# One PSUM pair instead of two in the early expert blocks, a store moved ahead of the first load, and a rolled main loop

## The edit

The alternation of PSUM pairs in the eleven early blocks is shifted by one, so that the last of them uses banks 0, 1. The four gate blocks and the block behind them all use banks 0, 1, and the matmuls of each wait for the GELU of the block just before instead of the one before that. GpSimd stores the last early block before it waits for the gate matrix's stores and issues the first loads of `Ain` and `Gb`, instead of behind them. TensorE's main loop becomes a loop of four rounds with four steps each; in the first step of a round the first product waits for the whole of the previous block's output instead of three quarters of it.

```diff
--- before.py
+++ after.py
@@ -574,11 +574,11 @@
                     pool.dma_start(gdram[bass.ds(it * 2 + e, 1)].rearrange("c i j t -> i (c j t)"),
                                    gst[:, e].rearrange("p j t -> p (j t)")).then_inc(g_st[e], 16)
                     a_store(it * 2 + (CHOICE + e))
+            for b in range(CHOICE + GATES, AHEAD):
+                a_store(b)
             for e in range(2):
                 pool.wait_ge(g_st[e], 32)
             expert_in(0, 0)
-            for b in range(CHOICE + GATES, AHEAD):
-                a_store(b)
             with pool.Fori(0, MAIN // 2) as it:
                 for e in range(2):
                     expert_in(it * 2 + (e + 1), (e + 1) % 2)
@@ -848,7 +848,7 @@
 
             for b in range(CHOICE):
                 splits(n0 + b * TC, TC)
-                gelu(b, n0 + b * TC + TC, 2 * ((b + 1) % 2))
+                gelu(b, n0 + b * TC + TC, 2 * (b % 2))
 
             act.wait_ge(gate_in, 1)
             SC.activation(sel[:, 2], sel[:, 2], ACT.Exp).then_inc(gate_exp, 1)
@@ -866,8 +866,7 @@
                                 ps[:, 4 + g % 2].rearrange("p (k j) -> p j k", k=GT4)).then_inc(g_out[g % 2], 1)
                         if g % 2:
                             split(n0 + (CHOICE + e) * TC + SPL + g // 2, it * (2 * TC))
-                    gelu(it * 2 + (CHOICE + e), it * (2 * TC) + (n0 + (CHOICE + e + 1) * TC),
-                         2 * ((CHOICE + e + 1) % 2))
+                    gelu(it * 2 + (CHOICE + e), it * (2 * TC) + (n0 + (CHOICE + e + 1) * TC))
             for b in range(CHOICE + GATES, AHEAD):
                 splits(n0 + b * TC, TC)
                 gelu(b, n0 + b * TC + TC)
@@ -2296,7 +2295,7 @@
             for b in range(CHOICE):
                 if b >= 2:
                     pe.wait_ge(a_ok, b * 2 - 2)
-                u_block(n0 + b * TC, 0, 2 * ((b + 1) % 2))
+                u_block(n0 + b * TC, 0, 2 * (b % 2))
 
             pe.wait_ge(sel_ok, 1)
             pe.wait_ge(sub_ok, 8)
@@ -2317,10 +2316,9 @@
                         mm.then_inc(g_ps[b], 1)
                         if b:
                             if g == 1:
-                                pe.wait_ge(a_ok, it * 4 + 2 * (CHOICE + e - 1))
+                                pe.wait_ge(a_ok, it * 4 + 2 * (CHOICE + e))
                             j = g // 2
-                            tile(n0 + (CHOICE + e) * TC + j, it * (2 * TC), xh, xl, SL * j,
-                                 2 * ((CHOICE + e + 1) % 2), j == 0, j == TC - 1)
+                            tile(n0 + (CHOICE + e) * TC + j, it * (2 * TC), xh, xl, SL * j, 0, j == 0, j == TC - 1)
 
 
             n0 = BASE["peer"] + AHEAD * TC
@@ -2342,30 +2340,28 @@
                                            Ain[:, q, t, k * P:(k + 1) * P], ident)
                 mm.then_inc(a_T, 1)
 
-            def v_block(v, q, n, off=0):
+            def v_block(v, q, n, off=0, first=False):
                 pe.wait_ge(pl_ok, v + 1)
                 for c in range(4):
-                    if c >= 2 or not isinstance(v, int) or v:
-                        pe.wait_ge(v_out, v * 8 + (2 * c - 2))
+                    pe.wait_ge(v_out, v * 8 + max(2 * c - 2, 0 if first else -2))
                     for j in range(TL):
                         tile(n + TL * c + j, off, Ph[:, q], Pl[:, q], SL * j, 4 + 2 * (c % 2), j == 0, j == TL - 1)
 
             for b in range(CHOICE + GATES, AHEAD):
-                pe.wait_ge(a_ok, 2 * b - 2)
+                pe.wait_ge(a_ok, 2 * b)
                 u_block(n0 - (AHEAD - b) * TC)
             for b in range(2):
                 pe.wait_ge(g_out[b], 32)
             a_turn(0, 0, 16)
-            for rr in range(MAIN // 4):
+            with pe.Fori(0, MAIN // 4) as rr:
                 for i in range(4):
-                    v = 4 * rr + i
-                    n = n0 + 16 * v
-                    pe.wait_ge(a_ok, 2 * (AHEAD + v))
-                    u_block(n)
-                    if i == 0 and rr:
+                    n, off, v = n0 + 16 * i, rr * 64, rr * 4 + i
+                    pe.wait_ge(a_ok, rr * 8 + 2 * (AHEAD + i))
+                    u_block(n, off)
+                    if i == 0:
                         pe.wait_ge(mod_col, rr)
-                    a_turn(v + 1, (v + 1) % 2, 16 * ((v + 1) // 2 + 1))
-                    v_block(v, v % 2, n + 8)
+                    a_turn(v + 1, (i + 1) % 2, rr * 32 + 16 * ((i + 1) // 2 + 1))
+                    v_block(v, i % 2, n + 8, off, first=i == 0)
 
                 pe.wait_ge(mod_used, rr * KD + KD)
                 pe.wait_ge(gated, rr * 8 + 10)
```

## The computation

```python
s, i = lax.top_k(sub, PEER_TOPK)                      # scores against the keys
...
gate = jax.nn.softmax(top_s, axis=-1).astype(h.dtype)
...
    u = jnp.take(peer_u, i_blk, axis=0)
    a = jax.nn.gelu(jnp.einsum("td,thkd->thk", x_blk, u)) * g_blk
    v = jnp.take(peer_v, i_blk, axis=0)
    return jnp.einsum("thk,thkd->td", a, v)
```

## Where the time went without the edit

| what | before |
|---|---|
| time, median of 3 runs | 3869.87 us (3867.95 to 3870.99) |
| the profiled execution, its own time | 3867.95 us |
| its span | 3866.4 us |
| granted clock of TensorE, mean | 0.976 |
| TensorE busy | 3718.5 us, 96% |
| VectorE busy | 2687.5 us, 70% |
| ScalarE busy | 1798.8 us, 47% |
| GpSimd busy | 143.7 us, 4% |
| DMA | 825.73 MB, mean 214 GB/s |
| chain that ended last | TensorE 91%, VectorE 4%, ScalarE 3%, issue 2% |

### One profiled run, no edit

One profiled execution on the slowest core, in us unless ns is written; L12 is line 12 of the kernel. 1 busy time (PEld: TensorE's weight loads), 2 busy tenths in 40 slices (PEclk: granted clock), 3 DMA queues, 4 the chain that ended last, 5 costly groups with the idle time before them and its releaser, 6 DMA issues.

```text
span 3866.4 us, 50619 instructions
## 1 busy us (share of the span) xinstructions
PE 3718.5 (96%) x17238; PEld 3078.3 (80%) x17238; DVE 2687.5 (70%) x3498; ACT 1798.8 (47%) x2135; POOL 143.7 (4%) x208
## 2 busy tenths in 40 slices
PE   8999998999989999999999997999999889999998
PEld 6877776888778888888888886877778778888886
DVE  5655554548979687777778887688886555656667
ACT  5444343444445444444444444555654444545543
POOL 3000000000000000000000000010000000000000
PEclk9999988999999999999999998999999989999999
DMA  7865432546656988887887775454445545555553
GB/s 260 290 220 174 142 103 80 186 161 216 201 181 238 378 297 327 289 330 286 320 303 271 270 277 196 153 170 159 149 155 194 174 141 185 185 190 185 194 185 125
DMA packets 208585, 825.73 MB, mean 214 GB/s; under 512 B 23636, under 2 KB 24148, under 8 KB 194872
## 3 DMA queue, kind: packets, MB, share of 16 engines
q1 hardware_dynamic: 175832, 638.15, 48.7%
q10 hardware_dynamic: 14400, 102.77, 7.0%
q0 software_dynamic: 18208, 82.84, 5.8%
HBM read 785.39 MB, written 38.27 MB: 213 GB/s over the span
## 4 chain that ended last, share of the span: by engine, by line
PE 91%; DVE 4%; ACT 3%; issue 2%; DMA 0%; POOL 0%; DVEq 0%; SPq 0%; ACTq 0%
PE ps L2049 27%; PE ps L2051 27%; PE ps L2050 27%; PE ps L2315 2%; ACT hi L652 1%; DVE lo L1167 1%; PE ps L2178 1%; PE ps L2448 1%; PE ps L2341 1%; PE ps L2436 1%; PE ps L2460 1%; PE ps L2461 1%; PE ps L2462 1%; PE ps L2082 1%; PE ps L2565 0%
## 5 line engine op out<-in xcount | busy, mean ns | idle before, releaser
L1167 DVE TENSOR_TENSOR lo<-raw,hi 128x1024 fp32r<-128x1024 f32 x1217 | 1486.0, 1225 | 1015.3 <-ACT hi L652 1011.8
L652 ACT CAST hi<-raw 128x1024 fp32r<-128x1024 f32 x1217 | 1282.0, 1055 | 1867.9 <-PE ps L2051 1814.2
L2049 PE MATMUL ps<-hi,xh 128*128 128x512 f32 x2880 | 1139.2, 396 | 12.8 <-DVE lo L1167 9.0
L2051 PE MATMUL ps<-hi,xl 128*128 128x512 f32 x2880 | 1125.9, 391 | 0.0
L2050 PE MATMUL ps<-lo,xh 128*128 128x512 f32 x2880 | 1125.0, 391 | 0.0
L2049 PEld LDWEIGHTS ps<-hi,xh 128*128 128x128 f32 x2880 | 544.1, 189 | 131.9 <-issue 11.2
L2051 PEld LDWEIGHTS ps<-hi,xl 128*128 128x128 f32 x2880 | 543.0, 189 | 114.3
L2050 PEld LDWEIGHTS ps<-lo,xh 128*128 128x128 f32 x2880 | 544.0, 189 | 110.6
L2049 PE MATMUL ps<-hi,Ph 128*128 128x512 f32 x1024 | 401.8, 392 | 0.0
L2051 PE MATMUL ps<-hi,Pl 128*128 128x512 f32 x1024 | 399.1, 390 | 0.0
L2050 PE MATMUL ps<-lo,Ph 128*128 128x512 f32 x1024 | 398.9, 390 | 0.0
(11 more groups left out here) (426 smaller groups left out, 3669.8 us busy)
## 6 DMA issues: line engine op xcount, KB each, us to landing
raw<-in_peer_u SPq DMA_DIRECT2D x256, 512.0 KB, 4.6
raw<-in_peer_v SPq DMA_DIRECT2D x256, 512.0 KB, 4.4
mraw<-in_w_mod ACTq DMA_DIRECT2D x96, 1024.0 KB, 6.9
raw<-in_w_up SPq DMA_DIRECT2D x176, 512.0 KB, 3.3
raw<-in_w_in SPq DMA_DIRECT2D x144, 512.0 KB, 4.2
raw<-in_in SPq DMA_DIRECT2D x128, 512.0 KB, 3.3
raw<-in_w_down SPq DMA_DIRECT2D x88, 512.0 KB, 3.4
raw<-in_out SPq DMA_DIRECT2D x64, 512.0 KB, 3.4
```

Of the source, the lines that this page charges most:

```text
L652: SC.copy(hi[:, n0 % SPL], raw[:, n0 % RAW]).then_inc(hi_ready, 1)
L1167: V.tensor_tensor(lo[:, n0 % SPL], raw[:, n0 % RAW], hi[:, n0 % SPL].bitcast(F32), ALU.subtract).then_inc(lo_ready, 1)
L2049: PE_.matmul(acc, xhi[:, k0 + k, xs], H, start=s0, stop=False)
L2051: mm = PE_.matmul(acc, xlo[:, k0 + k, xs], H, start=False, stop=s1)
```

## Measured

Slower: a run takes 0.8% more time than it did.

The changed kernel takes 3900.02 us (median of 4 runs, 3897.96 to 3902.89) against 3869.13 us before (4 runs): 30.9 us more, a ratio of 1.008 with a 95% interval of 1.0062 to 1.0097. It is 0.8% slower: small, but clear of the noise, and more than twice the 13.7 us that the sum gave.

The account below looks back on a forecast made before the run. The prediction took TensorE to bound the kernel and summed 1.4 + 2.3 for GELU waits, 8 for the later first load and 2 for half-clock returns to 13.7 us: 3869.9 becomes about 3883.5 us, range 3876 to 3892.

Parts of the forecast that it names:

- the sum: Whole kernel: 1.4 + 2.3 + 8 + 2 = 13.7 us added to 3869.9, about 3883.5 us.
- TensorE bounds the kernel and every wait of it counts: Where the change acts: TensorE, busy 300.00 of 300.00 us in a tail loop, adds any wait to the time.
- rolling the loop costs a few tenths at each back-edge: TensorE's main loop: rolling saves nothing and should cost at most a few tenths at each of three back-edges.
- one PSUM pair costs 0.5 us in each of three gate blocks and 2.3 us behind them: Early blocks: TensorE waits for GELUs, 1.4 us in all for three gate blocks, about 2.3 for the last block ahead.
- the first load of the activations is exposed behind the last GELU, with 8 us and a restart at half clock of 2 us: After the last early block: store, load and transposes delay the next block about 8 us, half-clock returns add 2 us.
- the two terms: After the last early block: about 8 us for the later first load and transposes, 2 us for half-clock returns.
- The loads for the gates, put at nothing: First multiply by the gates: waits for a second load, but four tiles are split ahead, so nothing was added.

## Review

### Why the prediction was wrong

The kernel became 30.9 us slower, 3900.0 instead of 3869.1 us. The direction was right, the size was not: 13.7 us were forecast. Of the 32.5 us between the two profiled spans, 18.5 lie in the stage that builds the gates and starts the main loop, 12.0 in the main loop, and 2.2 in code that the change doesn't touch. The main cause of the miss is the rolled loop: each of its three back-edges left TensorE idle for about 5 us, while a block of its instructions was fetched.

**That TensorE bounds the kernel and every wait of it counts: right.** TensorE's busy time went from 3718.5 to 3722.1 us, and its new waits (15.1 us at the back-edges, 9.5 for the first load, 5.4 for the GELUs) come to 30.0 us.

**That rolling the loop costs a few tenths at each back-edge: wrong, and the largest miss.** The step was read from the tail loop, in which TensorE is busy for 300 of 300 us over several back-edges. That loop has nothing to fetch (below), so it said nothing of this one. In the main loop the last work of a round is a sum of 32 matmuls with one column each, 3.5 us in all, and then TensorE stood idle for 5.2, 4.9 and 5.0 us, in which no engine released it and DMA was 99 to 100% busy. With the loop rolled and nothing else changed the kernel took 3884.0 us against 3867.6, and its main loop 12.5 us more in the profiled execution; with the loop unrolled again in the changed kernel the main loop took 1.6 us more than before instead of 12.0. The price is hidden by work that is queued ahead: with the same short matmuls moved so that 48 long ones stand between them and the branch, the main loop took 736.8 us, as unrolled (736.2), and a back-edge only 0.3 to 0.5 us more than the step between any two matmuls. With 12 long ones the gaps were 0.8 us in the mean. And it grows with traffic: with the side loads, which are issued at that very moment, cut to a sixteenth, the gaps fell from 5.0 to 2.6 us.

What TensorE waits for can be seen in the trace. The profile lists a DMA queue of the kind `instruction`, whose packets have 16 KB. Its line in the page before and in the page after (packets, MB, share):

```profile
q8 instruction: 95, 1.56, 0.2%
```

```profile
q8 instruction: 103, 1.69, 0.2%
```

All five kernels with the rolled loop have 103 of these packets, and all three with the unrolled one 95. At each of the 15 back-edges of those five, one packet ended 1.65 to 1.74 us before the first matmul of the next round. At the first back-edge of the changed kernel the short matmuls ended at 1488.24, the packet ran from 1490.85 to 1491.78, and the matmul started at 1493.46. With 48 long matmuls ahead the packet ran from 1491.51 to 1492.56, while TensorE worked until 1494.08. With the side loads cut, the packets started 0.2 to 0.8 us before the short matmuls ended, instead of 2.2 to 2.6 us behind: the traffic puts off the start of the fetch and does not stretch it (the packet itself took 0.93 to 0.96 us with the full loads, 1.1 to 1.5 us with the small ones). That this queue serves TensorE is inferred from these times. In the tail loop it moved no packet at all from 2050 to 2330 us of the kernel before, and 10 in the 280 us from 1750 to 2030 of the main loop. So the back-edges of the tail loop had no fetch to wait for. The tail loop has about 415 matmuls and weight loads in a pass, a round of the main loop about 1700. Which size is the limit was not tested.

The Trainium skill, page "Runtime: NRT & Kernel Launch", section "Instruction fetch mechanics", says that a taken branch to code outside the window of two pages forces a DMA fetch of the target before execution can go on. The trace agrees: a packet of instructions ahead of the first matmul at each of the three back-edges, and no gap in the unrolled loop.

The gaps are 15.1 us and the main loop grew by only 12.0, since the granted clock falls behind the short matmuls in both kernels. In the kernel before, 7, 8 and 12 long matmuls went at 0.43 us instead of 0.23 behind the three sums, and in the changed kernel 7 behind each gap, as a part of the time at half clock passed while TensorE was idle (mean granted clock 0.59 to 0.62 in the gaps). So the third end of a round grew by 3.3 us only, and the stretch behind the last round, which has no back-edge, shrank by 1.2.

**That one PSUM pair costs 0.5 us in each of three gate blocks and 2.3 us behind them: the mechanism right, the term mis-sized.** It was 3.7 us in the sum, with 1.4 for the three gate blocks, where its own figures give 2.31 - 1.78 = 0.53 each and 1.6 in all. The kernel with this part alone took 7.7 us more (interval 4 to 11), and its stage 7.9. The 2.3 us were 2.3, and one gate block, with a wait of 0.51 us in that kernel, was as forecast. The other two, however, had a table load of ScalarE between the last cast and the GELU. It stood in the kernel before as well, with nobody waiting for it (timeline of the kernel before: L2315 are the one-hot matmuls, L846 the table load and the GELU, and L2049, the next tile's first matmul, runs ahead of the GELU):

```profile
1153.25 1.95 PE L2315 MATMUL ps<-oh,oh 128*128 128x128 f32 x16
1153.45 1.05 ACT L652 CAST hi<-raw 128x1024 fp32r<-128x1024 f32 x1 [2.15 <-PE ps L2051]
...
1154.52 1.28 ACT L846 ACT_TABLE_LOAD   x1
1154.95 0.48 PE L2049 MATMUL ps<-hi,xh 128*128 128x512 f32 x1
...
1155.81 1.27 ACT L846 ACTIVATE Ab<-ps,stat 128x512 f32<-128x512 f32 x2
```

After, the same matmul, now L2048, waits for it:

```profile
1155.24 1.95 PE L2314 MATMUL ps<-oh,oh 128*128 128x128 f32 x16
1155.44 1.04 ACT L652 CAST hi<-raw 128x1024 fp32r<-128x1024 f32 x1 [2.15 <-PE ps L2050]
...
1156.50 1.28 ACT L846 ACT_TABLE_LOAD   x1
...
1157.80 1.27 ACT L846 ACTIVATE Ab<-ps,stat 128x512 f32<-128x512 f32 x2
...
1159.19 0.49 PE L2048 MATMUL ps<-hi,xh 128*128 128x512 f32 x1 [2.00 <-ACT Ab L846]
```

From the start of the one-hot matmuls to the tile it is 3.95 us instead of 1.70: 2.25 us more in this block, and TensorE's wait was 2.00 us in both. The sum had taken the length of the GELU's path from the last early block, which has no such load. The Trainium skill, page "ScalarE activation tables: per-element evaluation and per-set limits", section "What a function is on this engine", puts two functions of different sets one load of 1283 ns apart; the traces show 1.28 us.

**That the first load of the activations is exposed behind the last GELU, with 8 us and a restart at half clock of 2 us: right.** The GELU ended at 1295.99, the load was issued at 1296.86 and landed 6.59 us later, and the eight transposes took 1.94 us at half clock instead of 0.88; the next block began 9.5 us behind the GELU instead of 0.04, and its first eight matmuls lost 1.7 us at half clock. That is 11.2 us, of which 2.8 are the clock's. Putting the store back in its place took 10.85 us off the stage, where 10 had been forecast for the two terms. The loads for the gates, put at nothing, cost nothing visible.

So two things made the miss: 12 us of back-edges taken for almost nothing, and about 4 us more for the single PSUM pair, most of it table loads that the kernel before had hidden. How the total divides holds to a few us: the loop alone cost 16.4 us and the rest of the change without the loop 19.8, by medians, which is 5 us more than both together cost, and within their intervals.

### What to carry to other kernels

Whether a loop's back-edge costs anything depends on two things: whether the loop's code is fetched again (look whether the profile's instruction queue moves packets while a loop runs), and what is queued ahead of the branch. Look at the last microseconds of the body, not at the busy share of another loop, and put short instructions (tiny matmuls, sums) well ahead of the branch and long ones last. Before buffering is taken away, write down the whole path of the engine that frees the buffer at each place where it stands, table loads and casts included, as hidden instructions become waits. A load whose consumer is the bottleneck should be issued ahead of any store that waits for later work in the same queue.

### What the runs showed of the hardware

- A back-edge of TensorE with 3.5 us of 32 short matmuls ahead of it left it idle for 5.2, 4.9 and 5.0 us, with 12 long matmuls behind those for 0.2, 1.9 and 0.3 us, with 48 long ones for 0.1 to 0.3 us.
- At all 15 back-edges in the traces a 16 KB packet of the instruction queue ended 1.65 to 1.74 us before the first matmul behind the branch. A tail loop with about 415 matmuls and weight loads in a pass had no such packet in 280 us, and no gap.
- The same back-edge took 2.6 us instead of 5.0 when the traffic of three 1 MB loads issued beside it was cut to a sixteenth: the packet of instructions started 2.4 to 3.1 us earlier, counted from the end of the short matmuls.
- Behind the 32 matmuls of one column (3.5 us, TensorE busy throughout by its records) the granted clock was 0.50 to 0.51 in the kernel before, and 7, 8 and 12 long matmuls went at 0.43 us instead of 0.23. In one round of the kernel with only the single PSUM pair none of the long matmuls behind them was slow.
- A table load of ScalarE between a cast and a GELU took 1.28 us. In the kernel before TensorE did not wait for it, and with one PSUM pair it waited 2.00 us at each of the two places.
